# First stages of a transformer block on one core: constants loaded later, weight splits and products in another order

**Profiler page.** How to read it: one execution, slowest core, us unless ns; L and a number is a source line. 1 busy time by engine, 2 the same in 40 slices (tenths; PEclk the granted TensorE clock), 3 DMA queues, 4 the chain that set the end, 5 groups by cost and what they waited for, 6 DMA issues and landing times.

```text
span 1275.7 us, 15666 instructions
## 1 busy us (share of the span) xinstructions
PE 1180.1 (93%) x5612; PEld 920.7 (72%) x5612; DVE 856.2 (67%) x1020; ACT 753.7 (59%) x899; POOL 464.1 (36%) x305
## 2 busy tenths in 40 slices
PE   2978999999999999996699999999999999999286
PEld 1766768888888888883477777777777777777175
DVE  4487662233332624346699999999999999999564
ACT  4234563213332322235299999989998999899434
POOL 1002000000000401100168877887788777874000
PEclk9998999999999999998699999999999999999688
DMA  9000221222233243616489999999999999997511
GB/s 354 26 1 1 99 67 66 95 89 90 91 98 99 67 150 98 242 49 262 147 326 382 382 387 384 377 379 392 380 393 384 381 386 388 388 387 301 195 55 50
DMA packets 91177, 283.53 MB, mean 222 GB/s; under 512 B 17409, under 2 KB 51201, under 8 KB 65409
## 3 DMA queue, kind: packets, MB, share of 16 engines
q1 hardware_dynamic: 71536, 263.73, 53.9%
q10 hardware_dynamic: 9200, 10.83, 2.5%
q0 software_dynamic: 10400, 8.42, 2.3%
HBM read 285.29 MB, written 23.33 MB: 242 GB/s over the span
## 4 chain that ended last, share of the span: by engine, by line
PE 86%; DVE 8%; ACT 3%; issue 1%; ACTq 1%; DMA 1%; SPq 0%; POOL 0%; POOLq 0%; DVEq 0%
PE bank L1573 18%; PE bank L1575 17%; PE bank L1574 17%; PE bank L1889 10%; PE bank L1893 9%; PE bank L1880 5%; PE bank L1901 4%; PE bank L1667 1%; PE bank L1698 1%; PE bank L1567 1%; PE bank L1791 1%; DMA y<-y_rows 1%; PE bank L1690 1%; ACTq L646 1%; DVE gu_lo L1345 1%
## 5 line engine op out<-in xcount | busy, mean ns | idle before, releaser
L1345 DVE TENSOR_TENSOR gu_lo<-gu,gu_hi 128x2048 fp32r<-128x2048 f32 x130 | 292.2, 2288 | 36.6 <-ACT gu_hi L899 36.5
L899 ACT ACTIVATE gu_hi<-gu 128x2048 fp32r<-128x2048 f32 x130 | 241.8, 1910 | 0.1
L1205 DVE TENSOR_TENSOR unit_lo<-unit_raw,unit_hi 128x2048 fp32r<-128x2048 f32 (+1 forms) x36 | 80.3, 2231 | 152.9 <-ACT unit_hi L796 152.8
L580 POOL DMA_INDIRECT xg<-m_rows,idx_x x65 | 132.2, 2033 | 72.5 <-PE bank L1880 69.1
L1351 DVE TENSOR_TENSOR dn_lo<-dn,dn_hi 128x2048 fp32r<-128x2048 f32 x65 | 148.3, 2282 | 1.1 <-ACT dn_hi L934 1.1
L1889 PE MATMUL bank<-gu_hi,xs 128*128 128x512 f32 x520 | 137.5, 407 | 4.7 <-issue 3.5
L796 ACT ACTIVATE unit_hi<-unit_raw 128x2048 fp32r<-128x2048 f32 (+1 forms) x36 | 65.5, 1820 | 127.7 <-PE bank L1575 117.3
L1893 PE MATMUL bank<-gu_lo,xs 128*128 128x512 f32 x520 | 128.7, 390 | 0.0
L588 POOL COPY idx_y<-tabs 64x1 int32 (+1 forms) x65 | 124.3, 1912 | 0.0
L934 ACT ACTIVATE dn_hi<-dn 128x2048 fp32r<-128x2048 f32 x65 | 124.1, 1909 | 0.0
L574 POOL COPY idx_x<-toks 64x1 int32 (+1 forms) x65 | 106.2, 1634 | 25.5 <-DVE toks L1417 25.4
(11 more groups left out here) (320 smaller groups left out, 2312.6 us busy)
## 6 DMA issues: line engine op xcount, KB each, us to landing
gu<-in_w_e_gate_dram SPq DMA_DIRECT2D x65, 1024.0 KB, 8.5
gu<-in_w_e_up_dram SPq DMA_DIRECT2D x65, 1024.0 KB, 11.7
dn<-in_w_e_down_dram SPq DMA_DIRECT2D x65, 1024.0 KB, 7.1
unit_raw<-in_w_in_dram SPq DMA_DIRECT2D x20, 1024.0 KB, 5.1
unit_raw<-in_w_gproj_dram SPq DMA_DIRECT2D x8, 768.0 KB, 4.3
unit_raw<-in_w_mla_o_dram SPq DMA_DIRECT2D x4, 1024.0 KB, 4.7
unit_raw<-in_w_out_dram SPq DMA_DIRECT2D x4, 1024.0 KB, 5.0
wpg<-in_w_ple_gate_dram SPq DMA_DIRECT2D x4, 1024.0 KB, 13.6
```

The costliest lines, as they stand in the source:

```text
L580: pool.indirect_dma_start(out=xg[b][0:CAP, :], out_offset=None, in_=m_dram[:, :], in_offset=bass.IndirectOffsetOnAxis(ap=idx_x[b][:], axis=0),
L899: act.activation(gu_hi[b][:, :, c].rearrange("p r k n -> p r (k n)"), gu[u][:, :, c].rearrange("p r k n -> p r (k n)"), ACT.Copy).then_inc ...
L1345: dve.tensor_tensor(*(m[:, :, c].rearrange("p r k n -> p r (k n)") for m in (gu_lo[u], gu[u])), gu_hi[u % 2][:, :, c].rearrange("p r k n - ...
```

**Starting point.**

| | before |
|---|---|
| median of 3 runs | 1275.89 us |
| the profiled execution: its own time | 1277.49 us |
| the profiled execution: span of the trace | 1275.7 us |
| TensorE (PE) busy | 1180.1 us, 93% |
| VectorE (DVE) busy | 856.2 us, 67% |
| ScalarE (ACT) busy | 753.7 us, 59% |
| GpSimd (POOL) busy | 464.1 us, 36% |
| chain of waits, share of TensorE | 86% |

**Task.**

```python
a = rmsnorm(h, g_mix[i])
z = a @ w_in[i]
z_u, z_v, c_q, c_kv, k_rope, gate_a, gate_b = jnp.split(z, cuts, axis=-1)
y_a = gmlp_branch(gelu(z_u), gelu(z_v), g_gv[i], w_spatial[i], b_spatial[i], w_gproj[i])
y_b = mla_branch(c_q, c_kv, k_rope, g_cq[i], w_uq[i], g_ckv[i], w_ukv[i], w_mla_o[i])
h = h + (sigmoid(gate_a) * y_a + sigmoid(gate_b) * y_b) @ w_out[i]
h = h + hierarchical MoE(rmsnorm(h))          # 64 experts
h = h + sigmoid(rmsnorm(h) @ w_ple_gate) * (p @ w_ple_proj)

def mla_branch(...):                          # 512 rows, 8 heads
    q = rmsnorm(c_q, g_cq) @ w_uq             # 384 -> 8 x (128 + 64)
    kv = rmsnorm(c_kv, g_ckv) @ w_ukv         # 256 -> 8 x (128 keys + 128 values)
    # rotary on the 64-wide parts of q and on k_rope, block-causal softmax, values, @ w_o
```

**Patch.** ScalarE issues no load ahead of its first computation: the gains, the rotary tables and the biases are issued between the evictions of the latent chunks, and a one-column square root stands before the first tile of `x`. The splits of the second query piece, of both rotary query pieces and of the key and value weights move in between the latent chunks (two of the tops get another place in memory). The transposes of the spatial matrices move from before the queries to between the first query products, through bank 0. All eight keys come first, then the scores of head 0, then all eight values; the banks of the products evicted by VectorE are dealt anew, and the rotary tops of the queries move between the keys.

```diff
@@ -89,9 +89,9 @@
         wkr_hi = at("wkr_hi", 144, [P, ND, P], F32R)
         wpe = [at(f"wpe{i}", 96 + 4 * i, [P, 3, 4, ROPE]) for i in range(2)]
         wpe_lo = [at(f"wpe_lo{i}", 96 + 4 * i, [P, 3, 4, ROPE], F32R) for i in range(2)]
-        wpe_hi = [at(f"wpe_hi{i}", (148, 144)[i], [P, 3, 4, ROPE], F32R) for i in range(2)]
+        wpe_hi = [at(f"wpe_hi{i}", (148, 92)[i], [P, 3, 4, ROPE], F32R) for i in range(2)]
         wc_hi = [at(f"wc_hi{c}", 104 + 4 * c, [P, ND, P], F32R) for c in range(5)]
-        uq_hi = [at(f"uq_hi{i}", (138, 132)[i], [P, 3, 4, NOPE], F32R) for i in range(2)]
+        uq_hi = [at(f"uq_hi{i}", (138, 124)[i], [P, 3, 4, NOPE], F32R) for i in range(2)]
         ukv_hi = at("ukv_hi", 0, [P, 2, NH * KVW], F32R)
         vv = at("vv", 88, [P, NT, NH, VH])
         xs = at("xs", 104, [P, NT, D])
@@ -256,7 +256,7 @@
 
 
         w_top, w_rest = sem("w_top"), sem("w_rest")
-        W_KR, W_UQ, W_UKV = 6, 7, 11
+        W_KR, W_UQ, W_PE, W_UKV = 6, (7, 9), (8, 10), 11
         A_SPLIT = 2 * NT
         C_SPLIT = A_SPLIT + 5
         O_SPLIT = C_SPLIT + NH
@@ -387,7 +387,7 @@
         s_bank = [(1, 384), (2, 0), (1, 0), (0, 0)]
         s_order = [1, 3, 0, 2]
         s_ready = [1, 2, 4, 4]
-        Q_BANKS = [5, 6, 7, 0, 5, 6, 7, 0, 5, 6, 7, 5]
+        Q_BANKS = [0, 5, 6, 7, 5, 3, 4, 5, 3, 4, 5, 3]
         N_D = len(Q_BANKS)
         p_off = [0, 128, 384, 768]
         t_bank = [(3, 0), (4, 0), (5, 0), (4, 384)]
@@ -639,17 +639,23 @@
 
         @block.scalar
         def _(act):
-            with nc.allow_non_contiguous_dma(reason="gains, one per partition"):
-                act.dma_start(gcq[:], g_cq[0].rearrange("(k p) -> p k", p=P)).then_inc(consts_in, 16)
-                act.dma_start(gckv[:], g_ckv[0].rearrange("(k p) -> p k", p=P)).then_inc(consts_in, 16)
-                act.dma_start(gvg[:], g_gv[0].rearrange("(k p) -> p k", p=P)).then_inc(consts_in, 16)
-            act.dma_start(cosT[:], cos_t).then_inc(rope_in, 16)
-            act.dma_start(sinT[:], sin_t).then_inc(rope_in, 16)
-            act.dma_start(bsp[:], b_spatial[0:1].to_broadcast([P, NG, P])).then_inc(bias_in, 16)
-            act.dma_start(brg[:], b_router_g[0:1, :].to_broadcast([P, NGRP])).then_inc(bias_in, 16)
-            act.dma_start(bre[:], b_router_e[0:1].to_broadcast([P, NGRP, EPG])).then_inc(bias_in, 16)
+            def gains_in():
+                with nc.allow_non_contiguous_dma(reason="gains, one per partition"):
+                    act.dma_start(gcq[:], g_cq[0].rearrange("(k p) -> p k", p=P)).then_inc(consts_in, 16)
+                    act.dma_start(gckv[:], g_ckv[0].rearrange("(k p) -> p k", p=P)).then_inc(consts_in, 16)
+                    act.dma_start(gvg[:], g_gv[0].rearrange("(k p) -> p k", p=P)).then_inc(consts_in, 16)
+
+            def rope_tables_in():
+                act.dma_start(cosT[:], cos_t).then_inc(rope_in, 16)
+                act.dma_start(sinT[:], sin_t).then_inc(rope_in, 16)
+
+            def biases_in():
+                act.dma_start(bsp[:], b_spatial[0:1].to_broadcast([P, NG, P])).then_inc(bias_in, 16)
+                act.dma_start(brg[:], b_router_g[0:1, :].to_broadcast([P, NGRP])).then_inc(bias_in, 16)
+                act.dma_start(bre[:], b_router_e[0:1].to_broadcast([P, NGRP, EPG])).then_inc(bias_in, 16)
 
             act.wait_ge(ident_ok, 1)
+            act.activation(rstd[:, 2 * NT:2 * NT + 1], eps[:], ACT.Sqrt)
 
             def row_root(src, trash, n, t, root):
 
@@ -692,18 +698,11 @@
             def uq_top(half):
 
                 arrived(act, PC_UQ + half)
-                if half == 0:
-                    act.wait_ge(x_mm, 2 * NT)
-                else:
-
-                    act.wait_ge(ws_mm, 3)
+                act.wait_ge(x_mm, 2 * NT)
                 act.activation(uq_hi[half][:], nope(piece(PC_UQ + half)), ACT.Copy).then_inc(w_top, 1)
 
             def wpe_top(half):
                 act.wait_ge(wpe_ok, half + 1)
-
-                if half:
-                    act.wait_ge(kr_mm, 1)
                 act.activation(wpe_hi[half][:], wpe[half][:], ACT.Copy).then_inc(w_top, 1)
 
             def rope_top(s):
@@ -730,35 +729,46 @@
                 act.activation(c_hi[:, c], cT[:, c], ACT.Copy).then_inc(op_top, 1)
 
 
-            for c in range(4):
-                c_square(c)
+            def ukv_top(k):
+
+                arrived(act, PC_UKV)
+                act.wait_ge(c_mm, 4)
+                act.activation(ukv_hi[:, k], piece(PC_UKV)[:, k], ACT.Copy).then_inc(w_top, 1)
+
+            def spatial_out(b):
+                act.wait_ge(ws_mm, b + 1)
+                act.activation(wsT[:, 4 * b:4 * b + 4].rearrange("p g t -> p (g t)"), bank[0][:], ACT.Copy)\
+                    .then_inc(ws_sb, 1)
+
+            gains_in()
+            c_square(0)
+            wpe_top(0)
+            uq_top(1)
+            c_square(1)
+            wpe_top(1)
+            rope_tables_in()
+            c_square(2)
+            biases_in()
+            c_square(3)
             c_root(0)
+            ukv_top(0)
             c_square(4)
             for c in range(3):
                 c_top(c)
+            ukv_top(1)
             c_root(1)
-            for b in range(3):
-                act.wait_ge(ws_mm, b + 1)
-                act.activation(wsT[:, 4 * b:4 * b + 4].rearrange("p g t -> p (g t)"), bank[1 + b][:], ACT.Copy)\
-                    .then_inc(ws_sb, 1)
-            for c in range(3, 5):
-                c_top(c)
-            wpe_top(0)
-            rope_top(0)
 
             for a in range(16):
                 act.wait_ge(qkA_mm, a + 1)
                 dst = qn[:, a] if a < NH else kn[:, a - NH]
                 act.activation(dst, bank[1 + a % 4][:], ACT.Copy).then_inc(qkA_sb, 1)
-                if a == 1:
-                    uq_top(1)
+                if a < 3:
+                    spatial_out(a)
                 if a == 2:
-                    wpe_top(1)
-                if a in (5, 6, 9, 10):
-                    rope_top((5, 6, 9, 10).index(a) + 1)
-                if a in (5, 6):
-                    arrived(act, PC_UKV)
-                    act.activation(ukv_hi[:, a - 5], piece(PC_UKV)[:, a - 5], ACT.Copy).then_inc(w_top, 1)
+                    for c in range(3, 5):
+                        c_top(c)
+                if a in (5, 8, 11, 13):
+                    rope_top((5, 8, 11, 13).index(a))
 
             def softmax_exp(hd):
                 for n, i in enumerate(s_order):
@@ -797,6 +807,7 @@
                     .then_inc(unit_top, 1)
 
             softmax_exp(0)
+            rope_top(4)
             for hd in range(NH):
                 if hd + 1 < NH:
                     softmax_exp(hd + 1)
@@ -1069,10 +1080,10 @@
                 weight_rest(c + 1, c_chunk(rest_of, c), c_chunk(piece, c), wc_hi[c][:])
 
             def uq_rest(half):
-                weight_rest(W_UQ + 2 * half, nope(rest_of(PC_UQ + half)), nope(piece(PC_UQ + half)), uq_hi[half][:])
+                weight_rest(W_UQ[half], nope(rest_of(PC_UQ + half)), nope(piece(PC_UQ + half)), uq_hi[half][:])
 
             def wpe_rest(half):
-                weight_rest(W_UQ + 2 * half + 1, wpe_lo[half][:], wpe[half][:], wpe_hi[half][:])
+                weight_rest(W_PE[half], wpe_lo[half][:], wpe[half][:], wpe_hi[half][:])
 
             def rope_parts(s, b):
                 past(dve, pe_add, s - 1)
@@ -1130,8 +1141,13 @@
                 dve.wait_ge(op_top, A_SPLIT + c + 1)
                 dve.tensor_tensor(c_lo[:, c], cT[:, c], c_hi[:, c].bitcast(F32), ALU.subtract).then_inc(op_rest, 1)
 
-            for c in range(4):
-                c_out(c)
+            c_out(0)
+            wpe_rest(0)
+            c_out(1)
+            uq_rest(1)
+            c_out(2)
+            wpe_rest(1)
+            c_out(3)
             dve.wait_ge(c_sb, 3)
             c_inverse(0, csq[:, 0])
             c_out(4)
@@ -1145,17 +1161,13 @@
                 c_scale(c)
             for c in range(3, 5):
                 c_rest(c)
-            wpe_rest(0)
-
-            dve.wait_ge(rope_in, 32)
-            dve.wait_ge(kr_mm, 1)
-            rope_parts(0, 7).then_inc(kr_mul, 1)
-
-            dve.wait_ge(ws_sb, 3)
-            dve.memset(wsT[CHUNK:P, :, 0:CHUNK], 0.0).then_inc(ws_zero, 1)
-            uq_rest(1)
-            wpe_rest(1)
-            rope_rest(0)
+
+            def ukv_rest(k):
+                weight_rest(W_UKV + k, rest_of(PC_UKV)[:, k], piece(PC_UKV)[:, k], ukv_hi[:, k])
+
+            def pe_parts(d):
+                dve.wait_ge(qkD_mm, d + 1)
+                rope_parts(d + 1, Q_BANKS[d]).then_inc(qkD_sb, 1)
 
             def value_out(n):
                 dve.wait_ge(qkD_mm, n + 5)
@@ -1163,17 +1175,18 @@
                 dve.tensor_copy(vv[:, t, 4 * q:4 * q + 4].rearrange("p h v -> p (h v)"), bank[Q_BANKS[n + 4]][:])\
                     .then_inc(qkD_sb, 1)
 
-            for d in range(4):
-                dve.wait_ge(qkD_mm, d + 1)
```

(73 more changed lines are left out.)

**Predicted.** TensorE sets the end, and the change acts where it is not fed in its first 140 us: 1275.9 - 8 (front) - 17.8 (middle) = 1250.1, put at 1251 us for some small new wait, range 1246 to 1259.

**Effect.** Faster: a run takes 2.2% less time than it did.

The changed kernel takes 1247.72 us (median of 4 runs, 1247.14 to 1248.49) against 1275.69 us for the kernel before (4 runs): ratio 0.9779, 95% interval 0.9762 to 0.9796, so 28.0 us less.

The account below looks back on a forecast made before the run.

Parts of the forecast that it names:

- The front: Before the first latent product: first square near 5.5 us instead of 13.5, first product near 24 instead of 31.9; 8 us gained.
- the middle: Latent products to first head: TensorE should run through without pause, recovering 12.0 us idle and 5.8 us of clock; 17.8 us gained.
- ScalarE was still issuing constants: Front: why the first square came only at 13.5 us, though x tiles landed between about 4.5 and 11.8 us.
- The table load of 1.28 us: Front: one ScalarE table load of 1.28 us leaves the chain, while later tiles may hold it up a little.
- stay bound by TensorE: Latent products, before the middle's idle stretches: TensorE remains their limit; no gain counted.
- small new waits: Rotary evictions and maxima on VectorE, close to the keys: some small new wait likely, moving 1250.1 to 1251 us.
- The idle part: Behind the latent products TensorE is busy 15.54 of 22.30 and 15.15 of 20.37 us; 12.0 us idle should go.
- The clock part: Granted clock of 0.97, 0.84 and 0.85 over busy times costs 0.5 + 2.4 + 2.9 = 5.8 us, expected back.
- the waits were for splits taken up late: Middle: ScalarE and VectorE took up weight splits behind rotary work; splits under the latent products remove the 12.0 us idle.
- nothing is lost there: Values moved behind the scores of head 0 cover its softmax as half did before; no loss counted.
- Lets queries start before the second inverse root: Middle: with splits under the latent products, queries need not wait for that root; within the 17.8 us.
- The way to a slower end: VectorE waits for late gains, rotary evictions delay first maxima, idle and clock drops return, 2 us added: 1278 us; slower 0.03.

**Why the prediction was right.**

The prediction was 1251 us (1246 to 1259), faster; measured were 1247.72 us. It held in direction and range. The front was right in its mechanism and sized too small; the middle was right in its sum, but its reason covered only a part of what brought it.

The main cause of the outcome is that TensorE, which sets the end, is fed without a break from the first latent product to the first head. With the front of the change alone on the kernel before, the time was 1265.05 us, so the front brings 10.6 us (ScalarE squares the first tile of x at 4.2 us instead of 13.5, as it no longer issues the constants first), and the middle the other 17.3 us, in which 12.0 us of waits vanish (10.2 for the rests of weights, 1.8 around the transposes) together with the matmuls at half clock behind them.

- "ScalarE was still issuing constants", so the front could start earlier: right. With the eight loads put back at the head of ScalarE's list the changed kernel took 1255.53 us, and the first latent product started at 29.5 us instead of 21.4. One issue held ScalarE for 6.66 us, and the first weight piece had landed at 17.2 us, 8.1 us ahead of ScalarE's first split of it, so in this queue the engine's time was the limit. The bytes, which the prediction had not in its argument, can be one too: with GpSimd issuing the same loads, which held neither ScalarE nor GpSimd, ScalarE waited 4.27 us for the first weight piece, the first product came at 25.0 us, and the time was 1250.5 us.
- The front was put at 8 us: this is the mis-sized term, 10.5 us at the first latent product and 10.6 us of time. The first square was taken for 5.5 us and came at 4.20, since x landed 3.4 us after an issue at 0.8. The table load of 1.28 us was named and then not added, being set against a hold-up by later tiles; that hold-up was some 0.7 us (17.2 us from first square to first product, against 16.5 with the loads put back at the head of ScalarE's list, when all tiles had landed before the first square). The chain behind the first square became shorter by 0.6 us more than the table load.
- The latent products "stay bound by TensorE": right, with 0.8 us given back. From 21.4 us on 13 matmuls went at steps of 0.43 us, where before 9 did from 31.9 us on; four more at 0.2 us each.
- The middle was put at 17.8 us, less 1 for small new waits: measured were 17.3 us. The idle part, 12.0 us, went entirely, and no new wait came. The clock part, read off as (1 - granted clock) x busy time, was 5.8 us; with the front of the change alone on the kernel before, the matmuls at steps of 0.43 us number 14 and 13, and 27 x 0.2 = 5.4 us.
- The reason given for the middle, that the waits were for splits taken up late, was part of it. The late splits did have TensorE wait (10.2 of the 12.0 us), and with them put back late the time was 1260.53 us. But the values behind the scores, which the prediction only cleared of harm ("nothing is lost there"), do much of the work. With four values back between the keys and the splits early it was 1257.09 us. VectorE has five rotary parts of 3.5 us each in this stretch, and values between the keys need their banks emptied by that same engine; behind the scores they come when the rotary parts are done. Early splits without the new order bring 8.0 us, the new order without the early splits 4.5, both 17.3 (each with the transposes between the query products, which were not tried alone): with the early splits and the old order TensorE still waits 5.7 us for VectorE, with the new order and late splits 9.5 us. The sum came out well since it took all idle time for gone, and not since the reason given would bring that much: the same reason, put to the early splits alone, would have given 17.8 us as well.
- "Lets queries start before the second inverse root": right, and it is the rest of the idle time. Before, ScalarE took the root at 71.8 us, then emptied three banks of transposes until 74.0, and the first query, which needed these banks, started at 74.1 after 1.8 us of waiting; in the changed kernel the first query starts at 60.7 us and the root comes at 62.1. So this wait was one for evictions behind the root in ScalarE's list, and not for a weight split.
- The way to a slower end, VectorE waiting for the late gains, did occur and cost TensorE nothing. From the timeline of the changed kernel:

```profile
31.49 0.69 DVE L1125 COPY cT<-bank 128x512 f32<-128x512 f32 x1 [1.92 <-DMA gvg<-in_g_gv_dram]
```

The first latent chunk was evicted 1.92 us late, from a bank that TensorE didn't want back at that time, being in its second chunk.

**What to carry to other kernels.**

Ask of every load at the head of an engine's list two things: how long its issue holds that engine, and whose bytes it delays. Handing the loads to another engine can answer the first and worsen the second, as with GpSimd here. Constants that are wanted 20 us later can be issued once the first operands and weights are under way. Work that prepares a later stage belongs under the stage in which its engines idle, but look then which engine is next in line: here the early splits brought 8 us without the new order and 17 only together with an order of products that kept evictions of the busy engine out of TensorE's way. Where TensorE sets the end, a removed wait is worth its length and what the matmuls behind it lose at the lower clock, both read from the rows, as long as no next wait takes its place.

**What the runs showed of the hardware.**

The issue of a load can take long: for the 256 KB of `cosT` it was 7.17 us before and 6.66 us with the loads put back on ScalarE, 5.17 us on SyncE, 0.35 us on ScalarE at 36 us when the DMA engines were nearly idle (busy share 0.01), and 0.59 us on GpSimd at 5.3 us, when they were busy. So on ScalarE and SyncE it was long only while other loads were under way, but not at every issue then: `sinT`, of the same size and issued right behind `cosT` before, took 0.62 us. On GpSimd none of the eight took over 1.1 us. It isn't a matter of size either: in the changed kernel the issue of `gcq`, 1.5 KB at 20.8 us, took 5.13 us. There it cost ScalarE nothing, whose weight splits went on beneath it from 21.4 to 26.6 us.

The Trainium skill (DMA: Bandwidth & Descriptors, Issuing engines are not separate DMA queues) says that loads started by different engines end up on the same 16 DMA engines, and that spreading them saves only the time to start them, "which is usually small relative to the DMA itself". The first half agrees with the traces: with GpSimd issuing the constants, SyncE's first weight piece landed 18.1 us after its issue instead of 12.4. The second did not hold for one load: with the constants at the head of ScalarE's list, the issue of `cosT` held ScalarE for 6.66 of the 15.8 us from issue to landing, and that set the start of the kernel.

The granted clock of a view is only as good as its records. In the changed kernel it is given as 1.00 from 21.3 to 59.0 us, yet the first 13 matmuls of 512 columns from 21.4 us on follow each other at 0.43 us, which is 512 columns at 1.2 GHz, and the later ones at 0.23 us. The first clock record of this trace starts at 27.1 us, where the steps become short, and time without a record is counted as 1.00. Where records lie they agree with the steps: in the kernel before one of 0.50 lasts from 25.6 to 35.8 us, and the matmuls at 0.43 us end at 35.9. The Trainium skill (TensorE: Matmul & The Clock Gate, Seeing it yourself) says that the clock events of a trace have been seen to be unreliable. What this trace shows is a missing record, for the 13 matmuls at 0.43 us; the records that there are up to the first head fit the steps.

How many matmuls ran at the longer step did not follow the length of the wait ahead of them. In the middle there was none behind waits of 0.82 to 1.80 us (in the kernel before and with splits or order put back), 8 behind one of 2.93 us (four values back between the keys), 14 and 13 behind 4.96 and 5.22 us (the kernel before), and 9 behind 7.27 us (splits late).
